# Modulation sums folded from 128 to 64 partitions before their product, and the first units issued in another order

### What does this kernel compute?

```python
hn = rms_norm(h, norm_mix_g[i])                     # first block
mix = stick_breaking_attention(hn, sb_w_qkv[j], ...)  # hn @ w_qkv comes first
...
c_act = jax.nn.silu(c)                              # second block; c is (1, 2048)
for l in range(DEPTH_2):                            # 2 layers
    mod = c_act @ ada_w[l] + ada_b[l]               # ada_w[l] is (2048, 6144)
    shift, scale, gate = [m[:, None, :] for m in jnp.split(mod, 3, axis=-1)]
    h = rms_norm_2(x, norm_g[l]) * (1.0 + scale) + shift
    z = h @ w_in[l]
    ...
```

### What was edited?

The two halves of a piece's accumulator, columns 0 to 511 and 512 to 1023, are stacked: two transfers within the chip copy partitions 64 to 127 of the first half to partitions 0 to 63 of ACF, and partitions 0 to 63 of the second half to partitions 64 to 127. VectorE adds the other 64 partitions of each half in place. ScalarE rounds the 512 columns of ACF to ACH, VectorE forms the low part, and ONR becomes block-diagonal with ones in two 64 x 64 blocks, so that one product gives the first half's sum in row 0 and the second half's in row 64. The tasks that follow move by up to two steps. At the start, the matmuls on the cleared operand after the first transposes go from five to one, units 0 to 3 are issued part by part (all high x high products, then high x low, then low x high) with the transposes of x inside them, the roundings of weights 3 and up are spread over later steps, and the squares of x, their sums and the first eviction come one or two steps later.

```diff
-        ACH = put("ACH", [128, 1024], F32R, off=oFB + 4 * K)
+        ACF = put("ACF", [128, 512], off=oFB + 4 * K)
+        ACH = put("ACH", [128, 512], F32R, off=oFB + 6 * K)
...
                 if kind < 2:
-                    after[d].append(("qk_evict", j, kind))
-                    after[d + 1].append(("qk_norm", j, kind))
-                    after[d + 5].append(("qk_turn", j, kind))
+                    o = 1 if (j, kind) == (0, 0) else 0
+                    after[d + o].append(("qk_evict", j, kind))
+                    after[d + 1 + o].append(("qk_norm", j, kind))
+                    after[d + 5 + o].append(("qk_turn", j, kind))
...
-            step = held.get(u, u - 2 if u < 3 else max(u - 4, 0))
+            step = held.get(u, u - 2 if u < 5 else (u - 3 if u < 9 else max(u - 4, 6)))
...
                 if items[-1][1][2] == 15:
                     l, pc, _ = items[-1][1]
-                    after[nxt - 2].append(("ada_high", l, pc))
-                    after[nxt - 1].append(("ada_low", l, pc))
-                    after[nxt + 2] += [("ada_sum", l, pc), ("ada_row", l, pc)]
+                    after[nxt - 3].append(("ada_fold", l, pc))
+                    after[nxt - 1].append(("ada_add", l, pc))
+                    after[nxt].append(("ada_high", l, pc))
+                    after[nxt + 1].append(("ada_low", l, pc))
+                    after[nxt + 4] += [("ada_sum", l, pc), ("ada_row", l, pc)]
                     if pc == 5:
-                        after[nxt + 6].append(("mod_load", l))
-                        after[nxt + 9].append(("mod_turn", l))
-                        after[nxt + 10].append(("gate_row", l))
+                        after[nxt + 8].append(("mod_load", l))
+                        after[nxt + 11].append(("mod_turn", l))
+                        after[nxt + 12].append(("gate_row", l))
...
         for c in range(4):
-            after[2 + c].append(("x_square", "in", c))
-        after[5] += [("rms_part", "in"), ("rms", "in")]
+            after[4 + c].insert(0, ("x_square", "in", c))
+        after[7] += [("rms_part", "in"), ("rms", "in")]
...
                 e.wait_ge(*one_r.at(0))
                 e.wait_ge(*ada_h.at(l, pc))
                 e.wait_ge(*ada_l.at(l, pc))
-                for i in range(2):
-                    pb = bank(("ada", l, pc, i))
-                    e.matmul(pb, ONR[:, :], ACH[:, i * 512:(i + 1) * 512], start=True, stop=False)
-                    e.matmul(pb, ONR[:, :], ACL[:, slot, i * 512:(i + 1) * 512], start=False, stop=True).then_inc(*T.filled(("ada", l, pc, i)))
+                pb = bank(("ada", l, pc))
+                e.matmul(pb, ONR[:, :], ACH[:, :], start=True, stop=False)
+                e.matmul(pb, ONR[:, :], ACL[:, slot, 0:512], start=False, stop=True).then_inc(*T.filled(("ada", l, pc)))
...
             x_first(0)
             x_first(1)
-            keep_warm(3)
-            x_turn("qkv", 1)
-            keep_warm(2)
+            keep_warm(1)
+
+            def product(n, k, t, part):
+                u, s = units[n], n % NH
+                w = (WH, WL, WH)[part][:, s, k * u.w:(k + 1) * u.w]
+                x = low_of[u.g][part // 2][:, u.k0 + k, t * 128:(t + 1) * 128]
+                return e.matmul(P[:, 2 * u.pair + t, 0:u.w], x, w, start=u.first and k == 0 and part == 0, stop=u.last and k == u.nk - 1 and part == 2)
+
+            def first_unit():
+                for k in range(2):
+                    e.wait_ge(*((w_high, 1) if k else first_h.at(0)))
+                    e.wait_ge(*x_high.at("first", k))
+                    for t in range(2):
+                        product(0, k, t, 0)
+                    e.wait_ge(*((w_low, 1) if k else first_l.at(0)))
+                    for t in range(2):
+                        product(0, k, t, 1)
+                    e.wait_ge(*T.emptied(("x_first", k)))
+                    for t in range(2):
+                        m = product(0, k, t, 2)
+                    if k == 0:
+                        x_turn("qkv", 1)
+                m.then_inc(unit_done, 1)
+
+            def unit_by_part(n):
+                e.wait_ge(*x_high.at("qkv", n))
+                e.wait_ge(w_high, n + 1)
+                parts = [(k, t) for k in range(2) for t in range(2)]
+                for k, t in parts:
+                    product(n, k, t, 0)
+                if n == 1:
+                    x_turn("qkv", 2)
+                e.wait_ge(w_low, n + 1)
+                for k, t in parts:
+                    product(n, k, t, 1)
+                e.wait_ge(*T.emptied(("x_turn", "qkv", n)))
+                for k, t in parts:
+                    m = product(n, k, t, 2)
+                m.then_inc(unit_done, 1)
+                side_tasks(n)
+
             def enter(n):
                 u = units[n]
                 if u.first and u.n:
                     e.wait_ge(pair_emptied[u.pair], u.n)
                 if u.c == 0:
                     await_rows(u.g, u.k0)
-                if n:
-                    e.wait_ge(w_low, n + 1)
+                e.wait_ge(w_low, n + 1)
 
             def rows(n, k, t):
-                u, s = units[n], n % NH
-                H, L = low_of[u.g]
+                u = units[n]
                 if u.g[0] == "z" and u.c == 0:
                     l, kt = u.g[1], u.k0 + k
                     e.wait_ge(*h_low.at(l, t, kt // 4, kt // 2 % 2 if kt < 4 else 0))
-                if n == 0 and t == 0:
-                    e.wait_ge(*T.emptied(("x_first", k)))
-                    e.wait_ge(*((w_low, 1) if k else first_l.at(0)))
-                wh, wl = WH[:, s, k * u.w:(k + 1) * u.w], WL[:, s, k * u.w:(k + 1) * u.w]
-                o = P[:, 2 * u.pair + t, 0:u.w]
-                xh, xl = H[:, u.k0 + k, t * 128:(t + 1) * 128], L[:, u.k0 + k, t * 128:(t + 1) * 128]
-                e.matmul(o, xh, wh, start=u.first and k == 0, stop=False)
-                e.matmul(o, xh, wl, start=False, stop=False)
-                return e.matmul(o, xl, wh, start=False, stop=u.last and k == u.nk - 1)
+                for part in range(3):
+                    m = product(n, k, t, part)
+                return m
...
             for n, u in enumerate(units):
-                if n in by_row:
+                if n == 0:
+                    first_unit()
+                elif n < 4:
+                    unit_by_part(n)
+                elif n in by_row:
                     two_by_row(n)
                 elif n - 1 not in by_row:
...
+            def ada_fold(l, pc):
+                q = 6 * l + pc
+                e.wait_ge(ada_used, ada_of(l, pc, 15) + 1)
+                if q:
+                    e.wait_ge(*ada_l.at((q - 1) // 6, (q - 1) % 6))
+                for i in range(2):
+                    here, there = slice(64 * i, 64 * i + 64), slice(64 - 64 * i, 128 - 64 * i)
+                    e.dma_start(ACF[here, :], ACC2[there, q % 2, 512 * i:512 * i + 512]).then_inc(s_fold, 16)
+
             def ada_high(l, pc):
-                slot = (6 * l + pc) % 2
-                if l == 0 and pc == 0:
-                    e.activation(ONR[:, :], ONE, ACT.Copy).then_inc(*one_r.up(0))
-                e.wait_ge(ada_used, ada_of(l, pc, 15) + 1)
                 q = 6 * l + pc - 1
+                if q < 0:
+                    for i in range(2):
+                        same, other, p = slice(64 * i, 64 * i + 64), slice(64 - 64 * i, 128 - 64 * i), slice(64 * i, 64 * i + 64)
+                        e.activation(ONR[p, other], ONE[p, other], ACT.Copy, scale=0.0)
+                        m = e.activation(ONR[p, same], ONE[p, same], ACT.Copy)
+                    m.then_inc(*one_r.up(0))
+                e.wait_ge(*ada_s.at(l, pc))
                 if q >= 0:
-                    e.wait_ge(*T.ready(("ada", q // 6, q % 6, 1)))
-                e.activation(ACH[:, :], ACC2[:, slot, :], ACT.Copy).then_inc(*ada_h.up(l, pc))
+                    e.wait_ge(*T.ready(("ada", q // 6, q % 6)))
+                e.activation(ACH[:, :], ACF[:, :], ACT.Copy).then_inc(*ada_h.up(l, pc))
 
             def ada_row_(l, pc):
                 q = 6 * l + pc - 1
+                name = ("ada", l, pc)
                 if q >= 0:
                     e.wait_ge(s_mod[q // 6], 32 * (q % 6 + 1))
+                e.wait_ge(*T.ready(name))
+                for p in (0, 64):
+                    m = e.activation(ROW[p:p + 1, :], T.ap(name)[p:p + 1, :], ACT.Copy)
+                m.then_inc(*T.drained(name))
+                e.wait_ge(*T.emptied(name))
                 for i in range(2):
-                    name, p = ("ada", l, pc, i), 32 * i
-                    e.wait_ge(*T.ready(name))
-                    e.activation(ROW[p:p + 1, :], T.ap(name)[p:p + 1, :], ACT.Copy).then_inc(*T.drained(name))
-                for i in range(2):
-                    e.wait_ge(*T.emptied(("ada", l, pc, i)))
-                    e.dma_start(mods[l:l + 1, pc * 1024 + 512 * i:pc * 1024 + 512 * i + 512], ROW[32 * i:32 * i + 1, :]).then_inc(s_mod[l], 16)
```

(27 more changed lines are left out.)

### Where does the old version spend its time?

How to read it: one execution, slowest core, us unless ns; L and a number is a source line. 1 busy time by engine, 2 the same in 40 slices (tenths; PEclk the granted TensorE clock), 3 DMA queues, 4 the chain that set the end, 5 groups by cost and what they waited for, 6 DMA issues and landing times.

```text
span 1916.6 us, 24537 instructions
## 1 busy us (share of the span) xinstructions
PE 1908.9 (100%) x9030; PEld 1598.7 (83%) x9030; DVE 1516.9 (79%) x2066; ACT 1045.7 (55%) x1541; POOL 137.3 (7%) x88
## 2 busy tenths in 40 slices
PE   9999999999999999999999999999999999999999
PEld 7888888888888888888888888888888888888887
DVE  5798888777777777777686568888898688888986
ACT  6656556555544444444445455566655555667562
POOL 1232233000000000000000000001100000010000
PEclk9999999999999999999999999999999999999999
DMA  7787877889888898888887556655556466555554
GB/s 260 243 278 241 301 244 249 269 278 315 284 297 286 291 303 283 309 286 296 293 294 250 195 154 181 194 162 162 162 194 195 146 194 174 174 168 160 195 189 143
DMA packets 226410, 445.18 MB, mean 232 GB/s; under 512 B 15883, under 2 KB 57885, under 8 KB 226035
## 3 DMA queue, kind: packets, MB, share of 16 engines
q1 hardware_dynamic: 225875, 443.42, 71.1%
q10 hardware_dynamic: 416, 0.19, 0.0%
HBM read 441.39 MB, written 2.16 MB: 231 GB/s over the span
## 4 chain that ended last, share of the span: by engine, by line
PE 97%; DVE 1%; DMA 1%; ACT 0%; issue 0%; SPq 0%; POOL 0%; ACTq 0%; DVEq 0%
PE P L759 30%; PE P L761 30%; PE P L760 30%; PE P L496 2%; PE P L596 1%; PE P L635 1%; PE P L634 1%; DMA RAW<-in_sb_w_qkv_dram 1%; PE P L620 0%; PE P L556 0%; DVE WL L1177 0%; PE P L642 0%; PE P L535 0%; PE P L536 0%; ACT WH L1146 0%
## 5 line engine op out<-in xcount | busy, mean ns | idle before, releaser
L1177 DVE TENSOR_TENSOR WL<-RAW,WH 128x1024 fp32r<-128x1024 f32 (+1 forms) x649 | 790.4, 1224 | 286.2 <-ACT WH L1146 283.5
L1146 ACT ACTIVATE WH<-RAW 128x1024 fp32r<-128x1024 f32 (+1 forms) x647 | 669.0, 1045 | 523.9 <-PE P L761 336.6
L759 PE MATMUL P<-WH,AH 128*128 128x512 f32 (+1 forms) x1536 | 603.2, 393 | 1.0 <-DVE AL L1174 0.7
L761 PE MATMUL P<-WH,AL 128*128 128x512 f32 (+1 forms) x1536 | 593.8, 387 | 0.0
L760 PE MATMUL P<-WL,AH 128*128 128x512 f32 (+1 forms) x1536 | 592.9, 386 | 0.0
L759 PE MATMUL P<-WH,BH 128*128 128x512 f32 x896 | 352.5, 393 | 0.0
L761 PE MATMUL P<-WH,BL 128*128 128x512 f32 x896 | 349.1, 390 | 0.0
L760 PE MATMUL P<-WL,BH 128*128 128x512 f32 x896 | 348.8, 389 | 0.0
L761 PEld LDWEIGHTS P<-WH,AL 128*128 128x128 f32 x1536 | 288.3, 188 | 58.6
L759 PEld LDWEIGHTS P<-WH,AH 128*128 128x128 f32 x1536 | 288.6, 188 | 57.6 <-DVE AL L1174 1.0
L760 PEld LDWEIGHTS P<-WL,AH 128*128 128x128 f32 x1536 | 288.8, 188 | 54.6
(11 more groups left out here) (267 smaller groups left out, 1433.9 us busy)
## 6 DMA issues: line engine op xcount, KB each, us to landing
RAW<-in_ada_w_dram SPq DMA_DIRECT2D x192, 512.0 KB, 5.0
RAW<-in_mlp_w_in_dram SPq DMA_DIRECT2D x128, 512.0 KB, 4.7
RAW<-in_mlp_w_out_dram SPq DMA_DIRECT2D x128, 512.0 KB, 5.3
RAW<-in_sb_w_qkv_dram SPq DMA_DIRECT2D x95, 512.0 KB, 5.3
RAW<-in_w_in_dram SPq DMA_DIRECT2D x80, 512.0 KB, 4.0
RAW<-in_w_in_dram SPq DMA_DIRECT2D x128, 256.0 KB, 3.2
RAW<-in_w_out_dram SPq DMA_DIRECT2D x64, 512.0 KB, 4.5
RAW<-in_sb_w_o_dram SPq DMA_DIRECT2D x32, 512.0 KB, 5.4
```

The costliest lines, as they stand in the source:

```text
L759: e.matmul(o, xh, wh, start=u.first and k == 0, stop=False)
L761: return e.matmul(o, xl, wh, start=False, stop=u.last and k == u.nk - 1)
L1146: e.activation(WH[:, n % NH, 0:size], RAW[:, i % NR, 0:size], ACT.Copy).then_inc(w_high, 1)
L1177: return e.tensor_tensor(o, x, h.bitcast(F32), ALU.subtract)
```

### What were the times without the change?

| | before |
| --- | --- |
| median of 3 runs | 1918.77 us (1918.5 to 1918.95) |
| the profiled execution, its own time | 1918.41 us |
| its span in the profile | 1916.6 us |
| TensorE busy | 1908.9 us (100%), 9030 matmuls |
| VectorE, ScalarE, GpSimd busy | 1516.9 (79%), 1045.7 (55%), 137.3 us (7%) |
| chain that ended last | TensorE 97%, VectorE 1%, DMA 1% |
| TensorE's idle time with a named releaser | 3.1 us in 4 waits |
| granted TensorE clock | 1.00 in every stretch read |
| 512 KB weight load, issue to landing (medians by tensor) | 4.0 to 5.4 us |

### What was predicted before the run?

The prediction took TensorE to bound the kernel, busy for the whole span. From 1918.8 us it subtracted 5.4 us for 24 matmuls and 2.8 us for the start, giving 1910.6 us, range 1908.3 to 1914.0.

### Did it help?

The edit hardly moved the run time (-0.18%).

| | before | after |
| --- | --- | --- |
| median of 20 runs each | 1918.69 us (1918.1 to 1919.22) | 1915.18 us (1914.22 to 1916.36) |
| ratio after/before, 95% interval | | 0.9982 [0.9976, 0.9988] |
| the profiled execution, its own time | 1918.41 us | 1914.5 us |
| its span in the profile | 1916.6 us | 1912.7 us |
| VectorE busy | 1516.9 us | 1525.2 us |

The account below looks back on a forecast made before the run.

Parts of the forecast that it names:

- I count nothing for it: At the fold: 24 on-chip transfers and 12 pairs of half-height additions, on DMA queues and VectorE, were priced at nothing.
- The matmuls: At the modulation sums: 24 matmuls removed, each worth its spacing of 0.225 us, together 5.4 us saved.
- The start: In the first units: earlier first product, unit 1 2 us sooner, unit 3's wait gone; together about 2.8 us saved.
- TensorE never waits again for long: Behind the start: the reason given why the start's gain of about 2.8 us would be kept to the end.
- The way to the other side: At each fold: queue waits delay weight roundings, TensorE waits 0.7 us twelve times, ending at 1919 us; within 0.2%: 0.08, slower: 0.02.

### Why was the prediction wrong?

The kernel took 1915.18 us instead of 1910.6 us: 3.5 us of gain instead of 8.1, outside the range of 1908.3 to 1914.0.

**The main cause.** The direction was right, and the failed step is the one that said of everything the fold adds, "I count nothing for it". It costs 3.9 us, most of it through tasks that stand in VectorE's and ScalarE's in-order queues ahead of work that TensorE needs. Another 0.9 us of the miss are the start's. Four runs on the new start tell it apart. With half of the sum's matmuls gone, nothing put in their place and every task at its old step, the kernel took 1910.9 us, 7.4 us less than before. With each task of the sum at the change's later steps it took 1912.7 us, 1.6 us of the gain lost. With the transfers as well it took 1912.78 us, another 0.3 us. With the additions too, which is the whole change, it took 1915.18 us, another 2.05 us. The first three of these leave a part of the modulation out, so they are times of a schedule only; moving the folds, roundings and sums of the three pieces out of the attention's steps leaves nothing out, and that kernel took 1913.29 us, 5.3 us less than before. The single times of the whole change (1914.22 to 1916.36) and of the runs without additions (all at or below 1913.97) do not overlap. The intervals of the ratios do at their edges for the two runs at the later steps, so the main terms stand on the traces too, and the 0.3 us is within what the runs scatter.

How far TensorE is ahead of the kernel before (us), by transposes that all these kernels have; between two columns lies one sum, which should add 0.45 us:

| time in the kernel before | 125.61 | 201.67 | 277.64 | 361.53 | 434.68 |
| --- | --- | --- | --- | --- | --- |
| half the sum's matmuls, old steps, no fold | 1.76 | 2.20 | 2.22 | 2.75 | 3.58 |
| the same at the later steps | 0.46 | 0.47 | -0.09 | 0.37 | 1.20 |
| with the transfers | 1.63 | 1.62 | 1.08 | 1.19 | 2.02 |
| with the additions: the whole change | 1.90 | 1.89 | 1.34 | 0.04 | 0.31 |

The first column differs by how each profiled execution came through the start; what counts is the growth from column to column. The later steps show their loss in the first two intervals, the additions theirs in the last two: 1.40 us to 361 us and 0.56 us behind it, of the 2.05.

**Why additions that TensorE never waits for cost time.** In the attention's steps a second chain runs beside the weights' products: score products, ScalarE's logarithms, VectorE's low parts, sum products, VectorE's and ScalarE's exponents, GpSimd's masks, products with V. In the last block before the change it arrived just in time: the last products with V began at 336.35 us, and GpSimd's last mask was done at 331.10 + 4.91 = 336.01 us:

```profile
331.10 4.91 POOL L1637 TENSOR_TENSOR TA<-TA,CST 128x256 f32<-128x256 f32 x4 [9.27 <-ACT TA L913]
```

VectorE takes its tasks in order, and the two additions (1.38 us) stand ahead of the exponents. Without them the exponents came at 328.08 us, with them at 329.23 us, and TensorE waited 0.65 and 0.67 us for masks. The twelve product pairs took 4.27 us instead of 2.45. VectorE did not stand idle before these two additions, so it is their own time that delays. The additions cost time once more at 420.67 us, where TensorE waits for a low part of weights; none of the three kernels without additions has that wait. Behind the two additions of the next piece (406.69 us) VectorE begins a task at 411.23 us that it began at 408.65 us without them, 2.58 us later, while TensorE is 1.15 us later:

```profile
420.67 0.47 PE L743 MATMUL P<-WH,AH 128*128 128x512 f32 x1 [0.29 <-DVE WL L1226]
```

**Why the later steps cost time.** What costs most here is not the place of the sum's matmuls but of what ScalarE and VectorE do for the sum. Three places show it in the change's trace, and all three stay when the transfers and additions are left out; only the size of the third varies.

At 170 us: ScalarE's copies of the sum's two result rows and the issue of their transfers, at 152.54 us before, come at 156.78 us, and ScalarE then goes from a rounding of weights to the logarithms of the scores without the 1.16 us of idle time that it had there. TensorE's score products come 2.36 us earlier than before, the logarithms only 1.90, and a low part of weights behind them on VectorE makes TensorE wait 0.42 us. With these tasks at their old steps the wait is gone.

At 258 us: VectorE's subtraction for the sum's low part, at 230.46 us before, ahead of the score products, stands at 242.13 us, between the score products' tasks and the low parts (TNL) that follow from them. TensorE reaches the products with V 2.00 us ahead of the kernel before (256.30 against 258.30 us), the masks start only 1.35 us ahead, and TensorE waits 0.67 us. The sum's two matmuls, at 245.02 us, are still ahead of these products.

```profile
156.78 1.18 ACT L1172 ACTIVATE ROW<-P 1x512 f32<-1x512 f32 x2
```

```profile
242.13 0.68 DVE L1226 TENSOR_TENSOR ADL<-ACF,ACH 128x512 fp32r<-128x512 f32 x1
```

Masks before and after:

```profile
254.56 5.90 POOL L1637 TENSOR_TENSOR TA<-TA,CST 128x256 f32<-128x256 f32 x4 [8.66 <-ACT TA L913]
```

```profile
253.21 5.89 POOL L1693 TENSOR_TENSOR TA<-TA,CST 128x256 f32<-128x256 f32 x4 [9.79 <-ACT TA L949]
```

At 334 us the sum does change sides. Before, its four matmuls (0.97 us, 330.65 to 331.62 us) ran ahead of the products with V at 334.35 us; the change puts its two at 339.27 us, behind them, so TensorE, 1.34 us ahead at 300 us, comes to the products 2.32 us ahead, and the masks do not follow it. Against the run with the old steps, this interval brought 0.07 us less without the fold and 0.42 us less with the transfers.

```profile
330.65 0.43 PE L535 MATMUL P<-ACH,ONR 128*128 128x512 f32 x1
```

```profile
339.27 0.39 PE L539 MATMUL P<-ACH,ONR 128*128 128x512 f32 x1
```

From 125.61 to 361.53 us the run with the later steps loses 1.08 us against the one with the old steps: 0.43, 0.58 and 0.07 us in the three intervals. The other 0.5 us of the 1.6 is not placed. The subtraction and the row copies were not moved one by one, so their shares are read from the traces and not shown by a run of their own. Even with every task at its old step the join at 258 us had no room: the half sum brought 0.45 us ahead of it, and a wait of 0.5 us for a mask took it back.

**The matmuls.** Twelve sums save 0.45 us each, 0.225 us for a matmul: this term was right. TensorE's timeline shows the spacing, and the lead grows by 0.45 us at each of the last eight sums. So a matmul is worth its spacing of 0.225 us and not its 0.39 us of duration. The Trainium skill, "Perfetto Trace Analysis", section "Identifying the Most-Contended Engine", says that matmul busy time does not show how close a kernel is to its roofline, because pipelined TensorE instructions look smaller in the trace. In this trace too the busy time misleads, but a record looks longer than what the matmul costs, 0.39 us against 0.225.

**The start.** Of the 2.8 us forecast, 2.35 us showed at unit 5 and 1.90 us at 72 us; at 47.53 us the first product of a unit waits for a low part, which it did not before. By itself the start gained 1.9 us. Unit 1 came 2.02 us earlier, as the rounding of its weights allowed, and unit 3 2.63 us, as the wait ahead of it went, but unit 4 only 2.30. The start alone gained 0.9 us less than its term: the gaps that went were paid for in part by new ones behind them.

**"TensorE never waits again for long."** The list of waits before the change has no long wait behind the start, and the forecast read that as room. It says only that TensorE was never first. How much room the other chains had, a third of a microsecond at 336 us, stood in no row that the prediction used.

**The way to the other side.** The forecast feared that ScalarE would stand for VectorE, and VectorE for transfers queued behind weight loads. VectorE did stand 8.9 us for transfers, in 8 waits, but only 1.6 us of it in the attention's steps (at 143 and 230 us), and behind 437 us the lead grew by the full 0.45 us at each sum. With the transfers in and the additions out, the time was 0.3 us from that without both. In the two places where the additions cost time, at 324 and 407 us, VectorE had not stood for a transfer: the delay was its own work, not its wait.

### What carries over to other kernels?

An engine that never waits does not show how much earlier it could run: before pricing a cut on it, take the stage with the most dependent engines and compare when each operand was done with when it was used. Work that is moved to another engine is free only where that engine's in-order queue holds nothing urgent behind it. A join is a place where TensorE needs the result of another chain; work taken from ahead of a tight one, or moved behind it, gives back only the slack of that chain. So put the added work between the blocks: here, moving everything that belongs to the three sums out of the attention's steps was worth 1.8 us of the 3.9 lost (5.3 us of gain instead of 3.5). Keeping a sum ahead of the join while its fold stands between the blocks was not tried.

### What did the runs show of the hardware?

An addition over 64 partitions costs VectorE as much as a subtraction over 128 with the same 512 columns, so folding in two halves pays twice. In the last attention block of the profile after (nanoseconds, least, median and most; L1226 is the subtraction):

```profile
L1328 DVE TENSOR_TENSOR ACF<-ACF,ADA x2: 674/682/689, 324.4 to 325.0; 64x512 f32<-64x512 f32 x2
...
L1226 DVE TENSOR_TENSOR ADL<-ACF,ACH x1: 676/676/676, 331.1 to 331.1; 128x512 fp32r<-128x512 f32 x1
```

After the change, the transfers of 128 KB within the chip landed 2.2 to 8.0 us after issue (median 5.4), about as long as the 512 KB loads of modulation weights beside them (median 5.1 us), and each held ScalarE's queue for 0.47 to 0.90 us.

GpSimd's masks are slow just where they are needed. In the last block before the change, the masks of 256 columns on TN, made while VectorE read products from the PSUM, took 0.74 us in the median; the same operation on TA, made while VectorE worked on two operands in the SBUF, took 1.23:

```profile
L1637 POOL TENSOR_TENSOR TN<-TN,CST x4: 737/740/1673, 315.7 to 320.2; 128x256 f32<-128x256 f32 x4
```

```profile
L1637 POOL TENSOR_TENSOR TA<-TA,CST x4: 729/1226/1848, 331.1 to 335.3; 128x256 f32<-128x256 f32 x4
```

This fits the Trainium skill, "SBUF — State Buffer", section "SBUF: two separate sides", by which a VectorE operation with two SBUF inputs and a GpSimd operation that reads the SBUF take turns at one shared pair of ports, each holding it to its end. In the last block the four masks took 4.91 us together before the change and with every task at its old step. They took 5.28 us after the change, with or without the additions: there VectorE's subtraction for the sum's low part and then two subtractions of weights fall beside them. They took 5.89 us with the three sums' work moved out of the attention's steps, 0.98 us more than before, which is enough to explain why TensorE still waited 0.37 us there though the masks started 2.91 us earlier than in the kernel before. No run changed VectorE's work beside the masks and nothing else, so how much of the loss comes by this way is open.
